# A hybrid attention and RWKV-7 layer on eight cores: repeated semaphore waits left out

## The edit

A dictionary for each engine holds, for each semaphore of `done`, the highest value that the engine's list has waited for. `need` and `wait_read` give out a wait only when it asks for more than that. Semaphores only count up, so the waits left out are ones that could not have held the engine. All other instructions, their order, the buffers and the semaphores' increments are as before; waits on semaphores outside `done` (`bank_full`, `piece_done`, `low_v` and so on) stay.

```diff
+        passed = {engine: {} for engine in ("pe", "act", "dve", "pool")}
...
                 key, each, i = READER[name]
-                eng.wait_ge(done[key], each * t + i)
+                if each * t + i > passed["pe"].get(done[key].name, 0):
+                    passed["pe"][done[key].name] = each * t + i
+                    eng.wait_ge(done[key], each * t + i)
...
             def need(name, n):
-                if n > 0:
+                if n > passed["act"].get(done[name].name, 0):
+                    passed["act"][done[name].name] = n
                     act.wait_ge(done[name], n)
...
             def need(name, n):
-                if n > 0:
+                if n > passed["pool"].get(done[name].name, 0):
+                    passed["pool"][done[name].name] = n
                     pool.wait_ge(done[name], n)
...
             def need(name, n):
-                if n > 0:
+                if n > passed["dve"].get(done[name].name, 0):
+                    passed["dve"][done[name].name] = n
                     dve.wait_ge(done[name], n)
...
             def need(name, n):
-                if n > 0:
+                if n > passed["pe"].get(done[name].name, 0):
+                    passed["pe"][done[name].name] = n
                     pe.wait_ge(done[name], n)
```

## The computation

```python
def reference(x, ...):
    h = rms_norm(x, attn_norm_g)
    z = h @ w_in
    attn_out = sliding_window_attention(z[..., :c1], z[..., c1:c2], z[..., c2:c3], sinks)
    zr = z[..., c3:]
    zs = zr + (shifted(zr) - zr) * rwkv_mu
    rwkv_out = rwkv7_time_mix(...)   # S = S*w + (S a) b + v k, y = S r, for every token
    x = x + concatenate([attn_out, rwkv_out]) @ w_out
    h = rms_norm(x, mlp_norm_g)
    x = x + square(relu(h @ w_up)) @ w_down
    return rms_norm(x, final_norm_g)
```

## Where the time went without the edit

| | us |
|---|---|
| median of 3 runs (464.28 to 465.77) | 464.31 |
| the profiled execution's own time | 468.26 |
| its span on the slowest core, core 0 | 466.5 |
| spans of the other cores | 458.4 to 466.0 |

### One profiled run, no edit

One profiled execution on the slowest core, in us unless ns is written; L12 is line 12 of the kernel. 1 busy time (PEld: TensorE's weight loads), 2 busy tenths in 40 slices (PEclk: granted clock), 3 DMA queues, 4 the chain that ended last, 5 costly groups with the idle time before them and its releaser, 6 DMA issues.

```text
span 466.5 us, 15411 instructions; the slowest of 8 cores (458.4 to 466.5 us)
## 1 busy us (share of the span) xinstructions
PE 430.3 (92%) x6590; PEld 371.6 (80%) x6590; DVE 321.2 (69%) x501; ACT 239.1 (51%) x416; POOL 162.9 (35%) x181
## 2 busy tenths in 40 slices
PE   6999999999989978989889888999999799999993
PEld 5787888888879967878778777888887588888882
DVE  1864745545996746757667666776379899999993
ACT  4941000001434355655565555648726588787871
POOL 3827885322575331735355353542101000000000
PEclk9799999999998989999999999999999899999997
DMA  7979113111238630000000000010053999999911
GB/s 216 331 178 321 38 45 92 45 45 46 64 118 231 193 123 5 3 4 5 4 4 5 4 4 4 4 49 4 3 159 127 284 304 333 342 328 299 354 42 45
DMA packets 16050, 56.06 MB, mean 120 GB/s; under 512 B 2160, under 2 KB 2160, under 8 KB 15984
## 3 DMA queue, kind: packets, MB, share of 16 engines
q1 hardware_dynamic: 15984, 55.09, 37.6%
HBM read 54.56 MB, written 0.52 MB: 118 GB/s over the span
## 4 chain that ended last, share of the span: by engine, by line
PE 66%; issue 25%; DVE 6%; DMA 1%; ACT 1%; POOL 1%; POOLq 0%; SPq 0%; DVEq 0%; ACTq 0%
PE bank L1583 24%; PE bank L1530 16%; PE bank L1507 5%; PE bank L1535 4%; PE bank L1502 4%; PE bank L1840 2%; PE bank L1830 2%; PE bank L1819 2%; PE bank L1853 2%; DVE w_lo L1190 1%; DMA w_raw<-in_w_units 1%; PE bank L1805 1%; DVE zo L1162 1%; PE bank L1680 1%; DVE wu_lo L1172 1%
## 5 line engine op out<-in xcount | busy, mean ns | idle before, releaser
L1190 DVE TENSOR_TENSOR w_lo<-w_raw,w_hi 128x1024 fp32r<-128x1024 f32 x72 | 85.6, 1221 | 5.2 <-ACT w_hi L610 2.0
L610 ACT ACTIVATE w_hi<-w_raw 128x1024 fp32r<-128x1024 f32 x72 | 75.5, 1061 | 16.6 <-PE bank L1913 12.9
L610 ACT ACTIVATE wu_hi<-w_raw 128x1024 fp32r<-128x1024 f32 x20 | 20.8, 1056 | 88.9 <-PE bank L1530 58.9
L909 POOL TENSOR_TENSOR wu_lo<-w_raw,wu_hi 128x512 fp32r<-128x512 f32 (+1 forms) x20 | 43.5, 2175 | 58.0 <-ACT wu_hi L610 57.8
L610 ACT ACTIVATE GX<-bank 128x512 f32<-128x512 f32 (+1 forms) x80 | 39.9, 548 | 26.9 <-PE bank L1583 26.9
L1190 DVE TENSOR_TENSOR ET<-bank,level 128x256 f32<-128x256 f32 x80 | 30.2, 419 | 28.7 <-PE bank L1583 28.7
L968 POOL TENSOR_TENSOR ss<-ss,neg_half 128x1 f32<-128x1 f32 (+1 forms) x3 | 2.8, 928 | 111.6 <-DVE ss L1486 93.5
L1583 PE MATMUL bank<-GX,ET 64*64 64x128 f32 (+1 forms) x1024 | 35.2, 265 | 4.3 <-issue 4.2
L1530 PE MATMUL bank<-h_hi,wu_hi 128*128 128x512 f32 x112 | 34.9, 393 | 0.0
L1530 PE MATMUL bank<-h_lo,wu_hi 128*128 128x512 f32 x112 | 34.5, 389 | 0.0
L1530 PE MATMUL bank<-h_hi,wu_lo 128*128 128x512 f32 x112 | 34.5, 389 | 0.0
(11 more groups left out here) (236 smaller groups left out, 1064.7 us busy)
## 6 DMA issues: line engine op xcount, KB each, us to landing
w_raw<-in_w_rest SPq DMA_DIRECT2D x72, 512.0 KB, 8.7
w_raw<-in_w_units SPq DMA_DIRECT2D x20, 512.0 KB, 12.0
xs<-in_x_t SPq DMA_DIRECT2D x8, 512.0 KB, 11.7
x<-in_x_own SPq DMA_DIRECT2D x1, 512.0 KB, 3.3
gf_s<-in_g_final SPq DMA_DIRECT2D x1, 512.0 KB, 6.2
out<-y_out SPq DMA_DIRECT2D x2, 256.0 KB, 2.2
w2a_s<-in_w2a SPq DMA_DIRECT2D x1, 256.0 KB, 15.8
g_s<-in_g SPq DMA_DIRECT2D x1, 256.0 KB, 16.0
```

The lines of the kernel that those rows point to most:

```text
L610: return nc.scalar.activation(o, i, f, **kw)
L909: G.tensor_tensor(flat(wu_lo[n % UNIT_RING][:])[:, c], w_raw[n % RAW][:, c], flat(wu_hi[n % UNIT_RING][:])[:, c].bitcast(F32), ALU.subtrac ...
L1190: return V.tensor_tensor(o, a, b, op)
```

## Timing with the edit

New time over old: 0.9851, so faster.

The kernel after takes 458.35 us (median of 6 runs, 457.32 to 459.39), the kernel before 465.28 us beside it (6 runs, 464.28 to 466.66). The ratio is 0.9851, with a 95% interval of 0.9826 to 0.9875: 6.9 us, or 1.5%, faster. In several executions of the kernels further down some cores had a lower clock in the last stage, so there the recurrence is compared, which it left alone; two of these kernels have no undisturbed total at all (TensorE's waits alone, 468.81 to 486.15 us, and the matmuls added, 468.10 to 475.53 us), and the totals expected of them stay untested.

What follows compares the result with a forecast made beforehand. The prediction took TensorE's own instruction stream to set the pace in the tile recurrence. Seams (2.4 us) and mid-step gaps (0.5 us) summed to 2.9 us saved, giving 461.4 us, between 457.8 and 464.9 us.

Steps and rivals of the forecast that it cites:

- TensorE's own stream sets the pace: Tile recurrence, 125 to 335 us: TensorE busy 190.5 of 210 us; waits left out on other engines move nothing ending last.
- The number of waits: TensorE in the recurrence: about 50 repeated or implied waits per tile, about 400 over eight tiles.
- The seams between steps: TensorE between recurrence steps: 10 to 15 ns a wait, 400 about 4.8 us; half taken, 2.4 us.
- The gaps in the middle of a step: TensorE's instruction reading, gaps of about 1 us: some 3% fewer instructions take 3% of roughly 17 us, 0.5 us.
- the strongest case for slower: TensorE's recurrence: three or four more 1.1 us gaps exposed, passed waits give back nothing, 468 us; slower had 0.07.
- The sum, 2.9 us: Whole kernel: 2.4 us from seams between steps plus 0.5 us from gaps in the middle of a step.
- the likeliest case, 461.4 us: Whole kernel: predicted time 461.4 us, between 457.8 and 464.9 us.
- The side of the forecast: Whole kernel: faster by over 0.3% 0.64, within 0.3% 0.29, slower 0.07.
- the two terms of its size: TensorE in the recurrence: seams between steps, 2.4 us, and gaps in the middle of a step, 0.5 us.

## Review

### Why the prediction was right on the side and wrong on the size

The main cause, outright: TensorE's instructions come in blocks of 256, the next block starts to come only after the border between the last block and the present one is crossed, and with fewer waits to pass it comes sooner. 198 of 287 wait instructions are gone from six tiles of the recurrence. The packet with the next block now starts 1.05 us after a border and not 1.36 (medians), and the time that the array stands at borders fell from 15.7 us (12.6 us in a second profile of the kernel before) to 6.7 us, while all other time there stayed at 113.8 and 113.6 us. That the waits do it, and not the count of instructions or the place of the borders, is shown by runs. How they do it, through the 0.11 us that lie between the starts of two passed wait instructions, is read from the records. Some 3 us of the 15.7 match longer instruction packets in that one execution (1.13 us, and about 1.0 in every other).

- **That TensorE's own stream sets the pace, and the other engines' waits give nothing: right.** With TensorE's waits alone left out, the six tiles took 120.6 us, with the whole change 120.3 us. With only the others' left out they took 126.9 us, as the unchanged kernel did in its second profile (126.6 us).
- **The number of waits: mis-sized.** About 400 waits were counted in the code. The records show 497 fewer, in 266 instructions, as an instruction can hold two and a load carries one more.
- **The seams between steps (from the last load of one to the first of the next), forecast as 10 to 15 ns a wait and, by half, 2.4 us in all: wrong.** With the waits gone the seams within a squaring step kept their 0.05 us, that to lakv fell from 0.08 to 0.00 us and that to bu from 0.05 to 0.01 us: 0.1 us a tile. All time outside the borders moved by 0.2 us in six tiles, from 113.8 to 113.6. The sequencer (the part of TensorE that passes the waits) takes 0.11 us for each wait instruction, but at the seam from a0 to b0 it is 0.4 us ahead of the array, so their price is not visible there.
- **The gaps in the middle of a step, forecast to shrink by 0.5 us because there are 3% fewer instructions: the place was right, the rule was wrong, and this step failed by most, by more than ten times.** The stalls at borders lost 5.9 to 9.0 us in six tiles. They do not go with the number of instructions: with 256 loads and matmuls put back in the waits' place, the stalls stayed at 7.0 us. They go with the number of wait instructions: with 198 more of them than before, the six tiles took 133.4 us.
- **That the gaps fall at other instructions and three or four more are exposed (the strongest case for slower): not borne out.** With the borders moved by half a block the six tiles took 119.7 us.
- **The sum, 2.9 us, was under half of the 6.9 us measured.** The time, 458.35 us, lies inside the range of 457.8 to 464.9 us, near its lower end; the likeliest case, 461.4 us, was 3 us too high. It was the width of the range that held it, not the sum: that is luck. The side of the forecast rests on a right reading; of the two terms of its size neither held.

The page "Runtime: NRT & Kernel Launch" of the Trainium skill, section "Instruction fetch mechanics", says that instructions come in 16 KiB blocks of 256 and that the cost of crossing a boundary is "mostly hidden". The trace agrees on the blocks: packets of 16,384 bytes, gaps 256 instructions apart. It does not agree on the hiding: in this stream of short matmuls 12.6 to 15.7 of 126.6 to 129.6 us were stalls at boundaries. The page "PSUM — Partial Sum Buffer", section "Engine vs sequencer instructions", says that semaphore operations are executed on the sequencer itself; the records agree, as at the seam from a0 to b0 two waits start 0.53 and 0.42 us ahead of the load that stands behind them, while the array still works on a0.

What stays open: why the packet for a block starts 1.05 us after the border even with few waits, and how 0.11 us of sequencer time turns into 32 to 47 ns of the kernel's. That the lead hides the rest is argued from the records, not shown by a run. Why the instruction packets took longer in the first profile of the kernel before is not known either.

### What to carry to other kernels

When a profile shows "issue" gaps in a stream of many short instructions, count instructions between the gaps; if they stand 256 apart, look at the wait instructions between them: fewer of them made the gaps shorter here, and waits that cannot hold are cheap to take out (here 266 of them, 1.5% of the time, with no step moved). Do not price a wait by the seam that the array shows. How far apart two passed waits start (0.11 us) is no price either: a third to under a half of it came back here (32 to 47 ns), and 34 ns were lost when waits were added. And take a second profile before a gain is read from one: the same kernel differed by 3 us in the stretch that mattered. Where matmuls are long the same waits are free, as 126 of them were in the projection.

### What the runs showed of the hardware

- Two passed wait instructions of TensorE start 0.11 us apart, four to eight times as far as loads inside a step (0.014 to 0.025 us on average), though each is recorded as 51 ns long.
- At a border with a gap over 0.4 us the first load starts 1.37 to 1.45 us after the end of the instruction packet, in all eight profiles, and the packet itself takes 0.97 to 1.01 us in seven of them and 1.13 us in the first profile of the kernel before (medians).
- Stalls at borders differ between two profiles of one and the same kernel by 3 us of 129.6 us, while the rest of that stretch stayed within 0.2 us.
